# Attention slots in block pairs, query pieces spread over 21 slots, four modulation units moved into the output projection

**Profiler page.** The page is one execution under the profiler, slowest core; times in us unless marked ns, Lnnn a source line. Parts: engine busy times, 40 slices in busy tenths (PEclk is TensorE's granted clock), DMA queues, the critical chain, the costliest instruction groups (busy, mean ns, idle before and its releaser), DMA issues.

```text
span 1564.2 us, 32379 instructions; the slowest of 8 cores (1557.5 to 1564.2 us)
## 1 busy us (share of the span) xinstructions
PE 1433.9 (92%) x12052; PEld 856.0 (55%) x12052; DVE 618.4 (40%) x1525; ACT 460.7 (29%) x1012; POOL 151.5 (10%) x188
## 2 busy tenths in 40 slices
PE   1349799889899999999999999999999999999995
PEld 0128687567655886644444544444444444444584
DVE  0032476647764577220014323323313323313467
ACT  2354434445764587213210010010010010010044
POOL 1001033001000010100000000000000000000033
PEclk9999899989799999999999999999999999999998
DMA  9999999989994679994444444543543543545159
GB/s 196 238 163 165 165 173 175 156 139 165 163 167 94 146 134 260 203 144 81 83 80 76 87 82 67 96 81 60 101 81 58 98 81 64 91 80 128 28 69 162
DMA packets 107240, 190.81 MB, mean 122 GB/s; under 512 B 10400, under 2 KB 27664, under 8 KB 107088
## 3 DMA queue, kind: packets, MB, share of 16 engines
q0 software_dynamic: 79408, 151.53, 60.9%
q1 hardware_dynamic: 27680, 37.20, 8.3%
HBM read 315.02 MB, written 18.31 MB: 213 GB/s over the span
## 4 chain that ended last, share of the span: by engine, by line
PE 82%; DVE 5%; DMA 4%; ACT 3%; issue 3%; SPq 2%; another core or an unknown queue 0%; DVEq 0%; ACTq 0%; POOLq 0%
PE ps L1716 30%; PE ps L1728 30%; PE ps L1620 7%; PE ps L1391 5%; DMA XT<-xT 3%; PE ps L1493 2%; SPq L439 2%; PE ps L1468 2%; PE ps L1359 1%; DMA ring<-win_u 1%; DVE GV L705 1%; PE ps L1549 1%; DVE tmpa L649 1%; PE ps L1597 1%; DVE GO L747 1%
## 5 line engine op out<-in xcount | busy, mean ns | idle before, releaser
L1728 PE MATMUL ps<-HID,fring 128*128 128x512 bf16 (+3 forms) x3200 | 480.7, 311 | 0.0
L1728 PEld LDWEIGHTS ps<-HID,fring 128*128 128x128 bf16 x3200 | 251.7, 98 | 220.7
L1293 ACT ACTIVATE rl<-ps 128x512 f32<-128x512 f32 (+2 forms) x200 | 85.7, 458 | 659.6 <-PE ps L1716 659.3
L1716 PE MATMUL ps<-MTA,fring 128*128 128x512 bf16 (+2 forms) x1600 | 268.9, 311 | 1.7 <-ACT GU L1231 1.7
L1716 PE MATMUL ps<-GU,fring 128*128 128x512 bf16 (+2 forms) x1600 | 268.8, 311 | 0.0
L981 DVE TENSOR_TENSOR ACC<-ps,ACC 128x512 f32<-128x512 f32 (+2 forms) x352 | 173.4, 516 | 226.6 <-PE ps L1728 225.7
L927 DVE TENSOR_TENSOR HID<-rl 128x512 bf16<-128x512 f32 (+2 forms) x192 | 93.1, 512 | 349.6 <-ACT rl L1293 349.6
L1716 PEld LDWEIGHTS ps<-GU,fring 128*128 128x128 bf16 x1600 | 125.8, 98 | 114.7
L1716 PEld LDWEIGHTS ps<-MTA,fring 128*128 128x128 bf16 x1600 | 125.6, 98 | 114.9 <-issue 1.8
L561 POOL DMA_DIRECT2D fring<-wff_u x64 | 47.4, 741 | 740.1 <-PE ps L1728 361.9
L1391 PE MATMUL ps<-ring,HT 128*128 128x256 bf16 x720 | 86.1, 280 | 14.8 <-DMA ring<-win_u 10.4
(11 more groups left out here) (231 smaller groups left out, 1346.7 us busy)
## 6 DMA issues: line engine op xcount, KB each, us to landing
fring<-wff_u POOLq DMA_DIRECT2D x64, 1024.0 KB, 9.0
ring<-wada_u POOLq DMA_DIRECT2D x40, 1024.0 KB, 19.5
ring<-win_u POOLq DMA_DIRECT2D x12, 1024.0 KB, 20.6
ring<-wout_u POOLq DMA_DIRECT2D x10, 1024.0 KB, 18.5
XT<-xT SPq DMA_DIRECT2D x16, 608.0 KB, 37.1
fring<-wada_u POOLq DMA_DIRECT2D x8, 1024.0 KB, 9.0
xc<-xT SPq DMA_DIRECT2D x16, 256.0 KB, 5.1
xc<-xT SPq DMA_DIRECT2D x32, 128.0 KB, 7.3
```

The lines of the kernel that those rows point to most:

```text
L1293: e.activation(rl[G % 2][:, 0:n], ps[FBANK[(1, G)]][:, 0:n], AF.Relu).then_inc(f1_a, 1)
L1716: i = e.matmul(ps[FBANK[(1, G)]][:, 0:n], w[:, kc, j % 2, :], tiles_of(MTA if kc < 8 else MTG, kc % 8, (o, n)), start=kc == 0, stop=kc == 15)
L1728: i = e.matmul(ps[FBANK[(2, G)]][:, 0:n], w[:, k8, (m % 4) * 128:(m % 4 + 1) * 128], HID[:, (g * 8 + k8) % 16, o:o + n], start=k8 == 0, st ...
```

**Old kernel.**

| what | value |
| --- | --- |
| time, median of 3 runs | 1602.03 us (1566.18 to 1624.19) |
| profiled execution, its own time | 1565.83 us |
| its span (slowest core) | 1564.2 us, cores 1557.5 to 1564.2 |
| busy share PE / DVE / ACT / POOL | 92% / 40% / 29% / 10% |
| chain that ended last | PE 82%, DVE 5%, DMA 4%, ACT 3%, issue 3% |
| mean granted TensorE clock | 0.983 (core 1) |

**Computes.**

```python
def trunk_layer(x, c, attend, w_ada, b_ada, ...):
    sh_m, sc_m, gt_m, sh_f, sc_f, gt_f = adaln_params(c, w_ada, b_ada)      # silu(c) @ w_ada + b_ada, split in 6
    h = rmsnorm(x, g_pre_mix) * (1 + sc_m) + sh_m
    q, k, v, gu, gv = jnp.split(h @ w_in, SPLITS, axis=-1)                  # 1024 | 128 | 128 | 1024 | 1024
    ...
    attn_out = attend(q, k, v)
    gmlp_out, v_rows = gmlp_spatial_gate(jax.nn.gelu(gu), jax.nn.gelu(gv), gmlp_w_s, gmlp_b_s, gmlp_v_gain)
    merged = jnp.concatenate([rmsnorm(attn_out, g_attn_out), rmsnorm(gmlp_out, g_gmlp_out)], axis=-1)
    x = x + gt_m * rmsnorm(merged @ w_out, g_post_mix)
    h = rmsnorm(x, g_pre_ff) * (1 + sc_f) + sh_f
    f = jnp.square(jax.nn.relu(h @ w_ff1)) @ w_ff2                          # 2048 -> 8192 -> 2048
    x = x + gt_f * rmsnorm(f, g_post_ff)
    return x, k, v, v_rows

def sink_attend(q, k, v, bias, valid, sinks):                               # per block of 128: 256 keys, 16 heads of 64
    ...
    m = jnp.maximum(jnp.max(logits, axis=-1, keepdims=True), sink)
    p = jnp.exp(logits - m)
    probs = p / (jnp.sum(p, axis=-1, keepdims=True) + jnp.exp(sink - m))
    return jnp.einsum('...kgqj,...jkd->...qkgd', probs.astype(v.dtype), v)
```

**Change tried.** The order of the slots 8 to 15 goes from (blocks 0 to 3, heads group 2), (blocks 0 to 3, group 3) to block by block, groups 2 and 3 together. The 16 query pieces are reordered (both weight units for the first 512 tokens first) and lie in slots 0 to 7 and then 9, 10, 12, 13, 15, 16, 18 and 20, with banks of their own list (QBANK); their eviction stands ahead of the slot's exponentials. The first set of work buffers serves up to slot 21, and ON, SQO and ssa lie elsewhere. Ten modulation units stay in slots up to 21; units 36 to 39 are loaded into WX behind the slots and computed in the backward pass at k = 2, 3, 5 and 7, and the second and third load of WX (weights of the output projection) come after them. In the gMLP part VectorE does gate(s) ahead of gate_norm(s-1).

```diff
     Of = [sb("Of%d" % i, 16400 + 1024 * i, [1024]) for i in range(2)]
-    ON = [sb("ON%d" % i, 18448 + 512 * i, [1024], BF16) for i in range(2)]
-    SQO = sb("SQO", 19472, [1024], BF16)
+    ON = [sb("ON%d" % i, o, [1024], BF16) for i, o in enumerate((38472, 51408))]
+    SQO = sb("SQO", 51920, [1024], BF16)
     st4 = [sb("st4_%d" % i, 19984 + 16 * i, [16]) for i in range(4)]
-    ssa = [sb("ssa%d" % i, 20048 + 8 * i, [1]) for i in range(2)]
+    ssa = [sb("ssa%d" % i, 22256 + 8 * i, [1]) for i in range(2)]
     QS = sb("QS", 20064, [16, 32], BF16)
...
     ADA_STEP = {7: 21, 11: 22, 13: 23, 16: 24, 19: 25}
-    ADA_SLOT = {2 + 5 * i_ // 3: 26 + i_ for i_ in range(12)}
-    ADA_SLOT.update({23: 38, 27: 39})
+    ADA_SLOT = {t_: 26 + i_ for i_, t_ in enumerate((2, 4, 6, 8, 11, 12, 14, 17, 19, 21))}
+    ADA_LATE = {2: 36, 3: 37, 5: 38, 7: 39}
     T_WO = 22
...
     RINGU += [("i", 6), ("a", 19), ("i", 7), ("a", 20), ("i", 8), ("a", 21), ("i", 9), ("a", 22), ("a", 23), ("i", 10), ("a", 24), ("a", 25)]
-    RINGU += [("i", 11)] + [("a", n_) for n_ in range(26, 30)] + [("i", 12)] + [("a", n_) for n_ in range(30, 38)]
-    RINGU += [("o", 0), ("a", 38), ("o", 1), ("o", 2), ("a", 39)] + [("o", u_) for u_ in range(3, 8)]
+    RINGU += [("i", 11), ("i", 12)] + [("a", n_) for n_ in range(26, 36)] + [("o", u_) for u_ in range(8)]
...
         if kind == "i" and u > 8:
-            return {9: -7, 10: -1, 11: 7, 12: 15}[u]
+            return {9: -7, 10: -1, 11: 13, 12: 20}[u]
         if kind == "a" and u > 21:
...
     WOL = [(u_, HOME[pos_out(u_)], NTH[pos_out(u_)]) for u_ in range(8)]
-    WOL += [(2, 5, 1), (1, 6, 1)] + [(u_, WOL[7][1], WOL[7][2] + 1 + i_) for i_, u_ in enumerate((0, 7))]
+    WOL += [(2, 5, 3), (1, 6, 3)] + [(u_, WOL[7][1], WOL[7][2] + 1 + i_) for i_, u_ in enumerate((0, 7))]
     FSLOT = [(3600, 5648, 7696, 9744, -2048)[HOME[pos_out(u_)]] for u_ in range(3, 8)] + [20496, 50384]
...
     N_LO, N_V, G_FM = 30, 20, 70
-    QP = [(11 + i_ // 8, i_ % 2, ((0, 256), (256, 256), (512, 256), (768, 320))[i_ % 8 // 2]) for i_ in range(16)]
+    QP = [(w_, j_, o_) for o_, w_ in (((0, 256), 11), ((0, 256), 12), ((256, 256), 11), ((256, 256), 12), ((512, 256), 11),
+                                      ((768, 320), 11), ((512, 256), 12), ((768, 320), 12)) for j_ in range(2)]
+    QSLOT = [0, 1, 2, 3, 4, 5, 6, 7, 9, 10, 12, 13, 15, 16, 18, 20]
+    QBANK = [3, 5, 3, 6, 3, 6, 3, 6, 3, 6, 3, 6, 3, 3, 3, 3]
     NIN = G_FM + NFM + len(QP)
     UNIT_END = [N_LO + 5 * w + 5 for w in range(8)] + [G_FM + 1 + max(i for i, f in enumerate(FMG) if f[0] // 2 == w) for w in range(3)]
-    UNIT_END += [G_FM + NFM + 8, NIN]
+    UNIT_END += [G_FM + NFM + 12, NIN]
     GSTEP = [1, 4, 5, 8, 9, 11, 12, 14, 15]
...
-    def qp_bank(i):
-        return ps[6 if i % 2 == 1 and i >= 3 else 3]
-
-    SLOTS = [("p", i_ // 2, i_ % 2) for i_ in range(8)] + [("p", i_ % 4, 2 + i_ // 4) for i_ in range(8)]
+    def q_ready(qb, m):
+
+        o_ = ((0, 256), (256, 256), (512, 256), (768, 320))[qb // 2]
+        return G_FM + NFM - N_V + QP.index((9 + m, 1, o_)) + 1
+
+    SLOTS = [("p", i_ // 2, i_ % 2) for i_ in range(8)] + [("p", i_ // 2, 2 + i_ % 2) for i_ in range(8)]
     SLOTS += [("p", qb_, m_) for qb_ in range(4, 8) for m_ in range(4)] + [("s", i_, 0) for i_ in range(4)]
...
     def S2_of(t):
-        return S2E[t % 2] if t < 16 else S2[t % 2]
+        return S2E[t % 2] if t < T_WO else S2[t % 2]
...
     def Pb_of(t):
-        return PbE[t % 3] if t < 16 else Pb[t % 3]
+        return PbE[t % 3] if t < T_WO else Pb[t % 3]
...
     def PTs_of(t):
-        return PTsE[t % 2] if t < 16 else PTs[t % 2]
+        return PTsE[t % 2] if t < T_WO else PTs[t % 2]
...
     def st_of(t):
-        return st4E[t % 4] if t < 16 else st4[t % 4]
+        return st4E[t % 4] if t < T_WO else st4[t % 4]
...
     def Of_of(qb):
-        return OfE[qb] if qb < 4 else Of[qb % 2]
+        return OfE[qb] if qb < 4 else OfE[1] if qb == 4 else Of[qb % 2]
...
                 e.wait_ge(at_on, 8)
-            elif i == 4:
-                e.wait_ge(at_ot, 8)
             elif i == 7:
...
             load(pos)
-        for i in range(2):
-            if i == 0:
+        for n in range(36, 40):
+            if n == 36:
                 e.wait_ge(at_ex, NS)
-            else:
+            elif n == 37:
                 e.wait_ge(at_tr, NS)
                 e.wait_ge(at_pv, NS - 1)
+            else:
+                e.wait_ge(ada_mm, n - 1)
+            e.dma_start(out=WX[n % 2], in_=wada_d[ada_order[n]], max_dma_last_dim=4096).then_inc(ld_wx[n % 2], 16)
+        for i in range(2):
+            e.wait_ge(ada_mm, 39 + i)
             e.dma_start(out=WX[i], in_=wout_d[2 - i], max_dma_last_dim=4096).then_inc(ld_wx[i], 16)
...
                 ada_evict(21, 7)
-            gate_norm(s_ - 1)
             gate(s_)
...
                 ada_evict(23, 7)
+            gate_norm(s_ - 1)
         ada_evict(24, 7)
...
             s2, st = S2_of(t), st_of(t)
-            if t == 16:
+            if t == T_WO:
                 e.wait_ge(in_mm, NIN)
...
             e.wait_ge(at_rc, t + 1)
-            if m == 0 and qb >= 6:
+            if m == 0 and qb == 7:
                 e.wait_ge(at_on, qb - 1)
...
                 e.wait_ge(ld_row, 32)
+                e.wait_ge(gm_tr, 9)
             if qb >= 2:
...
             if t in ADA_SLOT:
-                ada_evict(ADA_SLOT[t], 7 if t < T_WO else 6)
+                ada_evict(ADA_SLOT[t], 7)
         for part in range(2):
...
             residual(i)
+            for n in {5: (36, 37), 9: (38,), 12: (39,)}.get(i, ()):
+                ada_evict(n, 5)
         e.wait_ge(cst2, 2)
...
             e.wait_ge(wo_mm, it + 1)
+            if it == 2:
+                e.wait_ge(at_on, 5)
             if it >= 3:
...
             e.wait_ge(at_o, SLOTS.index(("p", qb, 3)) + 1)
-            if qb == 0:
-                e.wait_ge(in_mm, NIN)
             if qb >= 2:
...
             w_, j, (o, n) = QP[i]
-            idx, bank = 2 * (w_ - 9) + j, qp_bank(i)
+            idx, bank = 2 * (w_ - 9) + j, ps[QBANK[i]]
             e.wait_ge(in_mm, G_FM + NFM + i + 1)
...
                 out_evict(t - T_WO - 1)
+            if t - 1 in QSLOT:
+                q_evict(QSLOT.index(t - 1))
             if t < NS:
                 exps(t)
-            if 1 <= t <= 16:
-                q_evict(t - 1)
             if t == 1:
...
         def ada_unit(n, bank):
-            w = unit(pos_ada(n)).rearrange("p (k j c) -> p k j c", k=16, j=2)
+            if n < 36:
+                w = unit(pos_ada(n))
+            else:
+                e.wait_ge(ld_wx[n % 2], 16 * (n // 2 - 17))
+                w = WX[n % 2]
+            w = w.rearrange("p (k j c) -> p k j c", k=16, j=2)
             if 2 <= n < 16:
...
             w = unit(pos_in(w_)).rearrange("p (k j c) -> p k j c", k=16, j=2)
-            if i == 3:
+            if i == 1:
+                e.wait_ge(gm_go, 9)
+            elif i == 3:
                 e.wait_ge(gm_cp, 9)
-            elif i >= 1:
-                e.wait_ge(in_ev, G_FM + NFM - N_V + (i if i < 3 else i - 1))
+            elif i >= 2:
+                e.wait_ge(in_ev, G_FM + NFM - N_V + max(q_ for q_ in range(i) if QBANK[q_] == QBANK[i]) + 1)
             for kc in range(16):
-                x = e.matmul(qp_bank(i)[:, 0:n], w[:, kc, j, :], HT[:, kc, o:o + n], start=kc == 0, stop=kc == 15)
+                x = e.matmul(ps[QBANK[i]][:, 0:n], w[:, kc, j, :], HT[:, kc, o:o + n], start=kc == 0, stop=kc == 15)
             x.then_inc(in_mm, 1)
...
             if m >= 2:
-                e.wait_ge(in_ev, G_FM + NFM - N_V + 8 * (m - 2) + 2 * (qb // 2) + 2)
+                e.wait_ge(in_ev, q_ready(qb, m))
             for k, s_ in enumerate(HEADS):
...
                     e.wait_ge(vz_v, 2)
+                    e.wait_ge(in_ev, G_FM + NFM - N_V + 2)
                 for s_ in range(4):
...
             if qb == 0:
-                e.wait_ge(in_ev, NIN - N_V)
+                e.wait_ge(in_ev, G_FM + NFM - N_V + 12)
             else:
                 e.wait_ge(at_oc, qb)
-            if qb in (4, 5):
-                e.wait_ge(ada_ev, 35 + qb)
             for c in range(8):
...
                 values(t - 3)
-            if t < len(QP):
-                q_piece(t)
+            if t in QSLOT:
+                q_piece(QSLOT.index(t))
             if t in ADA_SLOT:
-                if t > T_WO:
-                    e.wait_ge(at_oc, (t - 9) // 4 + 1)
-                ada_unit(ADA_SLOT[t], 7 if t < T_WO else 6)
+                ada_unit(ADA_SLOT[t], 7)
             if T_WO <= t < T_WO + 16:
                 if t == T_WO:
-                    e.wait_ge(ada_ev, 38)
+                    e.wait_ge(ada_ev, 36)
+                    e.wait_ge(in_ev, NIN - N_V)
                     e.wait_ge(at_oc, 4)
...
                     x.then_inc(sm_ss, 1)
+            if k in ADA_LATE:
+                ada_unit(ADA_LATE[k], 5)
             for i in X1S[0].get(k - 2, ()):
```

(1 more changed line is left out.)

**Effect.** Change in run time: +0.67%.

The changed kernel takes 1577.11 us (median of 14 runs, the lowest 1574.59 us) against 1566.59 us for the kernel before (14 runs, the lowest 1564.08 us). The ratio is 1.0067, 95% interval 1.0056 to 1.0078: about 10.5 us slower. One run of the changed kernel, with the clock of one die lowered, and four of the kernel before took over 1600 us; the ratio leaves such runs out. The profiled execution of after has a span of 1574.9 us, cores 1568.4 to 1574.9.

A forecast was written before the change was run, and what follows sets the result against it. The slots were taken as bound by TensorE up to slot 15, then by VectorE and ScalarE at a lowered TensorE clock. Gains 3 + 5 + 2 + 2 + 1 less 4 and 2 gave 7 us, to 1559; predicted 1560 us, range 1547 to 1604.

The forecast's parts named there:

- The four units' own work: Backward pass of the output projection, where TensorE is the chain: four modulation units entering it cost 4 us.
- Waiting for their loads: Backward pass: the third unit's load, issued three steps ahead of use, lands 9.0 us after issue; about 2 us of waiting.
- Slots 0 to 21 shorter by 10 us: Slots before the output projection: gains of 2 us at the start, 3 in slots 8 to 15, 5 in the stretch behind.
- the start up to slot 7: First slots: piece 1 no longer waits for the eviction of piece 0, a gain of about 2 us.
- slots 8 to 15: These slots lose three of eight query pieces until VectorE binds at about 3.4 us a slot; gain about 3 us.
- the stretch behind: From slot 15 to the first output-projection group: falls from 28.3 to about 23 us, a gain of 5 us.
- Two units fewer in slots 22 on: Output-projection slots: two modulation units leave, 0.84 us each, a gain of about 2 us with their gaps.
- Gate ahead of norm: VectorE's gate goes ahead of the gate norm in the gMLP part; a gain of 1 us at most.
- The strongest way to the slower side: Slots: modulation units wait for loads behind held ring buffers, thinner TensorE work loses its clock; 15 us more, 1581 us.

**Why the prediction was wrong.**

Forecast were 7 us less; measured were 10.5 us more, ratio 1.0067 (1.0056 to 1.0078). The main cause is the loads of the four modulation units that were moved into the backward pass of the output projection, and the delay of the output weights whose loads stand behind them. This pass went from 41.5 to 60.8 us (between the medians of its start and its end over the cores). With the units' work kept and only their four loads left out, the output weights loaded as before, it took 46.8 us and the whole kernel 0.9972 of the time before: the loads cost 14.0 us, more than the whole loss. With all units back in slots the pass took 41.5 us again. The measured 1577.11 us lies inside the stated range of 1547 to 1604 us, but by luck: its upper side was left open for the spread of the times of before, not for this cost.

Point by point:

- **The four units' own work, forecast at 4 us: nearly right.** It measured 5.3 us in the changed kernel, 5.1 in the old arrangement.
- **Waiting for their loads, forecast at about 2 us: this step failed.** It measured 14.0 us. The forecast took one load's landing time, 9.0 us, from the MLP stage and laid it beside the time of three steps, for one load. The landing time of one load was not far off: a late unit landed 11.9 us after its issue. What it left out is that seven weight loads of 1024 KB now follow each other, on one core for 71 us from the end of the slots into the last third of the pass, six of them through two buffers. The last three are output weights, which the kernel before loaded there too but earlier: on one core the last of them went out 33.2 us after the start of the pass in place of 7.5. The forecast put their delay at nothing, and TensorE waited 4.0 to 8.3 us a core for them, beside 3.2 to 6.7 us for the units; before it waited for neither. The DMA engines, with shares of 0.97, 0.39 and 0.01 from 520 to 550 us before, are full from 510 to 540, and a 128 KB piece of x went from 3.8 to 10.9 us. With most loads of x left out the pass took 54.2 us, so about half of the 14.0 us is competition with them; for the rest, the order of the two buffers and the mere size of the loads were not parted. TensorE's clock fell on top: 6.8 to 13.7 us of the pass at half clock on every core, none before and none without the late loads.
- **What a sum over DMA time would have told, as an estimate.** In the slots the full DMA engines moved 158 to 168 GB/s, so a 1024 KB load is some 6.4 us of all engines, four are about 26 us. On one core, from 510 to 550 us before, the shares 0.81, 0.97, 0.39 and 0.01 leave about 18 us free, most of it at the end of the pass, where it comes too late for units and output weights that are needed in its course. The engines were almost idle (share 0.06) for 30 us just ahead of the first late load, but its buffer lies on the slots' work buffers and was not free yet. The units had been loaded in the slots, under work that didn't wait for DMA.
- **Slots 0 to 21 shorter by 10 us: right in direction, too large.** They went from 89.1 to 83.1 us. By the median times since the first query piece, where the gain is 7.1 us in all, the start up to slot 7 gained 2.2 us (forecast 2), slots 8 to 15 gained 2.0 (forecast 3), and the stretch behind went from 27.7 to 24.8 us, 2.9 (forecast 5). That stretch was read as some six slots; from the piece in slot 15 to the first output-projection group in slot 22 it is seven. The reason given, that query pieces and block norms taken apart let TensorE fill VectorE's time and keep its clock, came in the trace: half clock in these slots went from 13.7 to 25.6 us a core to 3.4 to 13.7. But it holds only in part: with the new arrangement and all modulation units in slots they still took 87.8 us, and with the old arrangement and the two units taken out 88.4. Both together, without the late loads, gave 82.5. Why each needs the other was not isolated; the trace shows thin TensorE work at a clock of 0.82 and then 0.50 at the end of the old arrangement with ten units (one core), and up to 27 us at half clock on a core in the new one with 12 units, against 3.4 to 10.2 us with ten and no late loads. The clock is not all of it: cores with 3.4 us at half clock took 85.9 us with 12 units and 80.1 with ten. A cause that no run parts from the number is the place of the units: in the changed kernel one of them shares a slot with a query piece from slot 8 on, with all units back in slots six did.
- **Two units fewer in slots 22 on, forecast at 2 us: right,** 1.5 us. **Gate ahead of norm, at most 1 us:** the stretch up to the first query piece was 2.2 us shorter, and against a second run of the kernel before (324.2 us) 1.7 to 2.5 us in the three experiments that kept the new gate order and 0.4 in the one that didn't. But the kernel before itself took 327.2 and 324.2 us for this stretch in its two profiles, so the 2.2 us show nothing by themselves, and the gate order was not tried alone.
- **The strongest way to the slower side named waits for loads in the slots and a lowered clock there.** No such wait came: TensorE waited for no load in the slots of the changed kernel, on any core, and was at half clock for less time there than before. The waits came in the stage that had been priced with a single load. That this way's 1581 us lies near the measured time is luck.

**What to carry to other kernels.**

When a piece of work moves, price its load as well as its arithmetic: sum the DMA engines' free time in the stage it moves to, up to the point where the data is needed, and set the load's time at the full rate against it. Free time counts only from when a buffer is free. Count the loads that stand in a row with the new one, and what the loads behind it are needed for: here one load landed in 11.9 us where 9.0 had been taken, and yet the loads cost 14.0 us in place of 2. A reordering that comes together with such a move has to be tried with and without it: here two units fewer alone gained 0.6 us in the slots and the new order alone 1.2, of the 6.5 that both gave.

**What was not expected of the hardware.**

Loads that come late cost twice: beside the wait (8.3 to 12.9 us a core) TensorE ran 6.8 to 13.7 us of the pass at half clock, 1.2 in place of 2.4 GHz. And a transfer on another queue can be slowed far more than the one that crowds it: xC, 512 KB, took 22.2 to 34.0 us on the eight cores in place of 4.6 to 7.7, while a late 1024 KB load took 11.9 us against 9.6 in the MLP. Why xC was slowed so much more was not tried.
